# Thirty-two groups of zero matmuls at the head of a two-block transformer kernel

### What is the reference?

```python
def rms_norm(x, g):
    xf = x.astype(jnp.float32)
    r = lax.rsqrt(jnp.mean(xf * xf, axis=-1, keepdims=True) + NORM_EPS)
    return (xf * r).astype(x.dtype) * g

def swiglu(u, w_in, w_out):
    a, b = jnp.split(u @ w_in, 2, axis=-1)
    return (jax.nn.silu(a) * b) @ w_out

def first_block(x, p, positions, ...):
    h = h + FFN_RES_WEIGHT * swiglu(rms_norm(h, ffn1_norm[i]), ffn1_w_in[i], ffn1_w_out[i])
    ...
def reference(...):
    x = first_block(x, p, positions, ...)
    return second_block(x, attn_norm_2, w_in_2, ...)
```

### What was edited?

A tile `plain` of 4096 columns is laid into memory that later stages use, and VectorE zeroes it right after the first small tile. Behind the 16 idle turns TensorE waits for it and then runs 32 groups of matmuls on it. Each group repeats three matmuls, which take their weights and their columns from two places each; the places of a group are shifted by some elements against those of other groups. In 24 groups there are 8 repeats with T = 256 columns, in 8 groups 5 repeats with 512 columns. The results go to PSUM banks 3 and 2 and are not read.

```diff
--- before.py
+++ after.py
@@ -312,6 +312,9 @@
             return PB[:, at:at + n]
 
 
+        with ExitStack() as pa:
+            sb("ahead_of_plain", [P, 24], F32, pa)
+            plain = sb("plain", [P, 4096], F32R, pa)
         with ExitStack() as p1:
             with ExitStack() as pa:
                 CQ = sb("CQ", [P, NT, C1_SQ], F32, pa)
@@ -735,6 +738,32 @@
             fresh.append((nm + "_lo", 1, Uh, 0))
 
 
+
+        def turns(n, n_cols, w, x, banks=(3, 3)):
+
+            for j in range(n):
+                for k, (dw, dx) in enumerate(((w[0], x[0]), (w[0], x[1]), (w[1], x[0]))):
+                    pe.matmul(bank[banks[k % 2]][:, 0:n_cols], plain[:, dw:dw + P], plain[:, dx:dx + n_cols], start=j == 0 and k < 2,
+                              stop=j == n - 1, skip_group_check=True)
+
+        def placed_turns():
+            pe.wait_ge(*reach("plain_zeroed", 1))
+            W, X_ = 0, 1024
+            for d in (0, 1, 2, 4, 8, 12, 16, 24, 32, 48, 64, 96):
+                turns(8, T, (W, W + 512), (X_ + d, X_ + 1024 + d))
+            for s in (4, 8, 16, 24):
+                turns(8, T, (W + s, W + 512 + s), (X_, X_ + 1024))
+            for s, d in ((8, 8), (16, 16), (8, 24)):
+                turns(8, T, (W + s, W + 512 + s), (X_ + d, X_ + 1024 + d))
+            turns(8, T, (W, W + 512), (X_, X_ + 1024 + 8))
+            turns(8, T, (W, W + 512), (X_ + 8, X_ + 1024 + 16))
+            turns(8, T, (W, W + 512 + 8), (X_, X_ + 1024))
+            turns(8, T, (W, W + 512), (X_, X_ + 1024), (3, 2))
+            turns(8, T, (W, W + 512), (X_ + 8, X_ + 1024 + 8), (3, 2))
+            for d in (0, 4, 8, 16, 24, 32):
+                turns(5, 512, (W, W + 512), (X_ + d, X_ + 1024 + d))
+            for s in (8, 24):
+                turns(5, 512, (W + s, W + 512 + s), (X_, X_ + 1024))
 
         def idle_turns(n, b):
 
@@ -1883,6 +1912,7 @@
         @block.vector
         def _(_e):
             dve.memset(zero[:, :].bitcast(F32), 0.0).then_inc(S("zeroed"), 1)
+            dve.memset(plain[:, :].bitcast(F32), 0.0).then_inc(S("plain_zeroed"), 1)
             for t in range(NT):
                 dve_scaled("n1", t)
             half_lo(0, 0)
@@ -2474,6 +2504,7 @@
         def _(_e):
             pe.wait_ge(*reach("zeroed", 1))
             idle_turns(16, 3)
+            placed_turns()
             pe.wait_ge(*reach("ld_ident", 16))
             pe_norm("n1")
             idle_turns(4, 3)
```

### Where does the old version spend its time?

The page is one execution under the profiler, slowest core; times in us unless marked ns, Lnnn a source line. Parts: engine busy times, 40 slices in busy tenths (PEclk is TensorE's granted clock), DMA queues, the critical chain, the costliest instruction groups (busy, mean ns, idle before and its releaser), DMA issues.

```text
span 1360.2 us, 23084 instructions
## 1 busy us (share of the span) xinstructions
PE 1321.0 (97%) x9022; PEld 1205.8 (89%) x9022; DVE 942.9 (69%) x1369; ACT 769.3 (57%) x1153; POOL 211.7 (16%) x165
## 2 busy tenths in 40 slices
PE   9999999999999999999999999999999999999997
PEld 8999989889998999988999899989998778777876
DVE  6555565476566555566598885775766899999996
ACT  5333345575646333345655777435744677777774
POOL 1222220030001222220210342410002000202020
PEclk9999999999999999999999999999999999999999
DMA  8655544523344655544443444324455699999991
GB/s 311 210 186 183 189 161 142 185 94 112 126 147 158 206 186 182 189 146 129 163 156 125 136 146 145 102 94 155 147 170 193 233 388 362 341 366 342 362 338 44
DMA packets 73943, 263.44 MB, mean 194 GB/s; under 512 B 8320, under 2 KB 9600, under 8 KB 73728
## 3 DMA queue, kind: packets, MB, share of 16 engines
q1 hardware_dynamic: 72864, 260.39, 56.0%
q10 hardware_dynamic: 992, 1.86, 0.5%
HBM read 261.17 MB, written 1.05 MB: 193 GB/s over the span
## 4 chain that ended last, share of the span: by engine, by line
PE 75%; DVE 7%; ACT 2%; issue 1%; POOL 0%; DVEq 0%; ACTq 0%
PE bank L562 22%; PE bank L564 21%; PE bank L563 21%; DVE sb_wlo L519 3%; PE bank L2820 1%; PE bank L2795 1%; ACT sb_Uh L637 1%; DVE sb_wlo L506 1%; PE bank L654 1%; PE bank L2877 1%; ACT sb_whi L514 0%; PE bank L907 0%; PE bank L2704 0%; PE bank L2713 0%; PE bank L1314 0%
## 5 line engine op out<-in xcount | busy, mean ns | idle before, releaser
L506 DVE TENSOR_TENSOR sb_wlo<-sb_raw,sb_whi 128x1024 fp32r<-128x1024 f32 (+2 forms) x304 | 384.7, 1310 | 165.5 <-ACT sb_whi L490 165.3
L490 ACT ACTIVATE sb_whi<-sb_raw 128x1024 fp32r<-128x1024 f32 (+3 forms) x308 | 302.0, 1031 | 227.8 <-PE bank L564 222.3
L562 PE MATMUL bank<-sb_Uh,sb_whi 128*128 128x256 f32 x1216 | 350.7, 288 | 6.5 <-DVE sb_wlo L506 3.8
L563 PE MATMUL bank<-sb_Ul,sb_whi 128*128 128x256 f32 x1216 | 346.0, 285 | 0.0
L564 PE MATMUL bank<-sb_Uh,sb_wlo 128*128 128x256 f32 x1216 | 345.8, 284 | 0.0
L562 PEld LDWEIGHTS bank<-sb_Uh,sb_whi 128*128 128x128 f32 x1216 | 235.0, 193 | 12.9 <-issue 6.2
L563 PEld LDWEIGHTS bank<-sb_Ul,sb_whi 128*128 128x128 f32 x1216 | 235.2, 193 | 1.1 <-issue 0.2
L564 PEld LDWEIGHTS bank<-sb_Uh,sb_wlo 128*128 128x128 f32 x1216 | 235.2, 193 | 0.0
L562 PE MATMUL bank<-sb_whi,sb_Uh 128*128 128x256 f32 (+3 forms) x560 | 161.9, 289 | 7.1 <-DVE sb_Ul L646 5.3
L563 PE MATMUL bank<-sb_wlo,sb_Uh 128*128 128x256 f32 (+3 forms) x560 | 159.1, 284 | 0.0
L564 PE MATMUL bank<-sb_whi,sb_Ul 128*128 128x256 f32 (+3 forms) x560 | 159.0, 284 | 0.0
(11 more groups left out here) (409 smaller groups left out, 2249.8 us busy)
## 6 DMA issues: line engine op xcount, KB each, us to landing
sb_raw<-in_slabs SPq DMA_DIRECT2D x162, 512.0 KB, 4.6
sb_raw<-in_ffn_in SPq DMA_DIRECT2D x88, 512.0 KB, 4.5
sb_raw<-in_moe_in SPq DMA_DIRECT2D x50, 512.0 KB, 5.5
sb_raw<-in_ffn_out SPq DMA_DIRECT2D x44, 512.0 KB, 4.0
sb_raw<-in_moe_out SPq DMA_DIRECT2D x26, 512.0 KB, 5.6
sb_deep_free<-in_moe_in SPq DMA_DIRECT2D x16, 512.0 KB, 5.6
sb_deep_uh<-in_moe_in SPq DMA_DIRECT2D x16, 512.0 KB, 5.1
sb_deep_ul<-in_moe_in SPq DMA_DIRECT2D x16, 512.0 KB, 5.7
```

The source lines that it names most:

```text
L490: nc.scalar.activation(whi[:, i % NSLOT, c], raw[:, i % NSLOT, c], ACT.Copy).then_inc(S("hi_done"), 1)
L506: nc.vector.tensor_tensor(wlo[:, i % NSLOT, c], raw[:, i % NSLOT, c], whi[:, i % NSLOT, c].bitcast(F32), ALU.subtract).then_inc(S("lo_done ...
L562: pe.matmul(o, lh, rh, start=start, stop=False, skip_group_check=True)
L563: pe.matmul(o, lh, rl, start=False, stop=False, skip_group_check=True)
```

### How fast was the old version?

| | before |
|---|---|
| time, median of 2 runs | 1361.31 us (1359.59 and 1363.03) |
| span of the profiled execution | 1360.2 us |
| TensorE matmuls busy (PE) | 1321.0 us, 97% |
| TensorE weight loads busy (PEld) | 1205.8 us, 89% |
| VectorE busy (DVE) | 942.9 us, 69% |
| ScalarE busy (ACT) | 769.3 us, 57% |
| GpSimd busy (POOL) | 211.7 us, 16% |
| mean granted TensorE clock | 0.989 |

### What was expected?

TensorE, busy 97% of the span, was taken as the bound. Added matmuls of 69.1 + 27.6 = 96.7 us, less a 0.47 us stop, left 96.2 us; with 3 us off, 1454 us was forecast, range 1446 to 1464 us.

### Faster or slower?

Change in run time: +7.0%.

The changed kernel takes 1458.14 us (median of 2 runs, 1458.07 and 1458.22) against 1361.31 us. The ratio is 1.0704 with a 95% interval of 1.0679 to 1.0729, which is slower by 96.8 us. The spans of the two profiled executions differ by 1456.2 - 1360.2 = 96.0 us.

The account below looks back on a forecast made before the run.

Parts of the forecast that it names:

- The cause: TensorE's queue between idle turns and first norm's transposes: the added matmuls move everything behind them back, 96.2 us net.
- Nothing gives it back: TensorE's stops behind the added matmuls: no later stop can give more than fractions of a microsecond back.
- 0.47 us was forecast: Head of TensorE: the 0.47 us stop between the two halves of the transposes goes, since x is long ready.
- The zeroing is no wait: VectorE at the head: zeroing 4096 columns takes about 3.9 us, ending near 5.3 us, before idle turns end at 7.71.
- The price of a matmul: Added matmuls on TensorE: 576 at 0.12 us and 120 at 0.23 us, 69.1 and 27.6 us, together 96.7 us.
- The step that missed: Added groups on TensorE: displacements may let some run a few per cent closer; 3 us taken off as an estimate.
- That zeros cost next to nothing: Added matmuls on TensorE: both operands zero, so nearly free and time stays at 1361 us; chance 0.01 for within 2%.
- The upper tail of the prediction: Added matmuls at the idle turns' pace, 0.39 us for 512 columns: added work about 160 us; no separate chance given.

### Why was the prediction right, and which term of it was mis-sized?

The change put 696 matmuls of zeros into TensorE's queue at the head of the program, behind the 16 matmuls of zeros (idle turns) that already ran there and ahead of the transposes of the first norm. The forecast was 1454 us, in a range of 1446 to 1464 us; the measured time is 1458.14 us against 1361.31 us before.

**The cause.** The added time is the time that the matmuls stream on TensorE, in order, ahead of everything else. In the trace they run from 7.83 to 103.77 us without a gap, 95.9 us, and the spans differ by 96.0 us. With the matmuls left out, and the wide tile, its zeroing and the wait for it kept, the kernel took 1363.03 us against 1361.71 us for the kernel before (ratio 1.0006, interval 0.9991 to 1.002). So nothing else of the change costs time that could be told from the scatter.

**Nothing gives it back.** The prediction said that no later stop of TensorE could return more than fractions of a microsecond. That held for the waits at the head: between the transposes and the first projection, the first matmul of the first feed-forward layer, 0.78 us came back, where 0.47 us was forecast. Behind it single steps were larger, up to 1.5 us either way, and the last matmul lay 0.9 us further back for them, not less far. In the new stretch VectorE, ScalarE and GpSimd were idle from 20 to 100 us and the transfers all but stood still. The three weight slots were full, and the step of VectorE that frees the next half of one stands in its queue behind activations that need the transposes: the next load was issued at 108.89 us. Full slots were worth nothing: before, TensorE was busy for all of the 86 us from 14 to 100 us.

**The zeroing is no wait.** Forecast to end near 5.3 us, the zeroing of the wide tile ended at 5.67 us, while the idle turns ran until 7.83 us.

**The price of a matmul.** From the kernel's own rows the prediction took 0.12 us for 256 columns and 0.23 us for 512, which gave 69.1 + 27.6 = 96.7 us. Measured were 68.07 + 27.86 = 95.93 us, 0.8% less. The distance from start to start was the right measure: the lengths listed for one matmul, 281 and 394 ns, would have given 576 x 0.281 + 120 x 0.394 = 209 us.

**The step that missed** is the 3 us taken off because other places of the operands might let groups run closer. Against the sum from the kernel's own rows the matmuls cost 0.8 us less, not 3 us: with the 256 columns the groups ranged from 113.3 to 122.6 ns, but their mean was 118.2 ns against a price of 120 ns. That correction is the larger part of why the forecast lies 4 us under the measured time; without it the sum would have been 1361.3 + 96.2 = 1457.5 us. That this is within 1 us of the measured time is in part luck: ten runs of the kernel with the matmuls left out spread over 7.9 us. The reason behind it was also too simple. With all 24 groups of 256 columns at the very places of one of the 113.3 ns groups the distance was 118.7 ns throughout; with the first three groups read at other places, and the other 21 at the same places as in that run, it was 113.3 ns in all 21. The places of an operand alone do not set the pace; what ran before does too.

**The rivals.** That zeros cost next to nothing fell by the 95.9 us. With ones in place of zeros the stretch lasted 95.93 us as well. The upper tail of the prediction, the pace of the idle turns (0.39 us for 512 columns), did not come: the added matmuls ran at 0.12 us from the first one, and the granted clock stayed at 1.00 over the stretch. That 0.39 us is a mean of two paces. In the trace of the kernel before, most of the 16 turns follow each other after 0.43 us, and the last ones after 0.23 to 0.24 us, so the faster pace had set in before the place where the new matmuls were put. What made the first turns slow is not shown: the granted clock reads 1.00 over them too.

**What is left.** The first projection came 95.28 us later, the end of the span 96.0 us later. In between, stops of TensorE were followed by a lowered clock in one kernel and not in the other: over two stretches the granted clock was 0.94 and 0.93 before and 1.00 after, over a third 0.89 before and 0.83 after, and each moved the lag by 1.5 us. One stop, for GpSimd, was 1.6 us instead of 0.3 us. That this is chance and no effect of the added matmuls is argued, not shown in full: with the matmuls left out, the stop for GpSimd was 1.7 us all the same, and ten runs of that kernel ranged from 1357.81 us at a mean granted clock of 0.993 to 1365.73 us at 0.985.

### What carries over to other kernels?

Work put into the queue of the bounding engine ahead of its first dependent work cost its full streaming time here, and filled buffers behind it give nothing back if that engine did not wait for them. Before a price is read off a row that holds many instructions, look at the distances inside it: a mean can mix two paces. Price matmuls by the distance between starts in the same kernel, with the same pairs of weight load and matmul, and not by listed lengths. A difference of a few nanoseconds between two such streams is no property of their addresses until the stream has been run with different work ahead of it.

### What did the runs show of the hardware?

**Two steady paces of one stream.** With 128 columns of weights and 256 moving columns, the same instructions on the same places kept to 113.3 ns over 21 groups behind three groups at other places, or to 118.7 ns over 24 without them. The granted clock was 1.00 in both. The 113.3 ns came back in three programs, the 118.7 ns stands on one execution. With ones instead of zeros every group had the distance that it had with zeros, within 0.1 ns.

**Halving 256 columns saves almost nothing.** With a load of 128 columns of weights ahead of each matmul, 128 moving columns took 111.6 ns and 256 took 118.2 ns, while 512 took 232.2 ns. In the kernel before, 8 moving columns took 111.7 ns. With 64 instead of 128 columns of weights, 256 moving columns took 116.9 ns on average. So shortening one side alone saved 0.8 us of 68 us (weights) or 3.8 us (moving columns). Two nearly balanced sides would look like this, and so would a fixed price of each pair; no run tells them apart. Beside this, the Trainium skill, "TensorE: Matmul & The Clock Gate", states in its section "LDWEIGHTS (loading the stationary operand)" that a load takes its columns divided by 1.2 in nanoseconds, an estimate of 106.7 ns for 128 columns. The listed lengths of a load, 188 ns for 128 columns and 134 ns for 64, are longer but differ by 54 ns, which agrees with 64 / 1.2 = 53.3 ns; the 111.6 ns from start to start lie 5 ns above the estimate. By the section "Back-to-back issue gap" of that page of the Trainium skill, the isolated distance of a warm matmul is its columns divided by 2.4 plus 2.5 ns, an estimate of 109.2 ns for 256 and 215.8 ns for 512 columns. The matmuls here are not isolated, as each has its own load of weights, and they lie above both, at 113.3 to 122.6 ns and 229.0 to 234.1 ns; the measurement decides.

**The same stop does not always lower the clock.** In one stretch TensorE stopped for the same time in both kernels (30.00 - 28.18 = 1.82 us), and the granted clock over the stretch was 0.94 in one and 1.00 in the other.
